# Softmax attention of an encoder layer: from queries on the partitions to keys on the partitions, with every low half of the probabilities on VectorE

## The chip, the cores and the metric

The kernel runs on one core of a Trainium2 chip. The metric is the device time of one execution in microseconds (us), the median of several runs. Five engines run their own instruction streams and wait for each other on semaphores: TensorE (PE; its weight loads are PEld), VectorE (DVE), ScalarE (ACT), GpSimd (POOL) and SyncE (SP), which here only issues DMAs.

## The reference, cut to what matters

A hybrid encoder layer: one input projection, an mLSTM branch and an attention branch side by side, gates, and output projections. Only the attention differs between the two kernels. There are two sequences, of 1024 and of 512 tokens, 16 query heads of 64 channels and 4 key/value heads:

```python
def attend(qb):
    sc = jnp.einsum('bqkgd,bskd->bkgqs', qb, ka) * scale
    pr = jax.nn.softmax(sc, axis=-1)
    return jnp.einsum('bkgqs,bskd->bqkgd', pr, va)
...
y_a = (att * jax.nn.silu(z_a.astype(f32))).astype(x.dtype) @ w_ao
```

All of it is float32. The kernel reaches that with float32r matmuls on operands that are split into a rounded high half and the rest, the low half.

## The kernel before, in words

Four stages follow one another, each closed by a barrier of all engines: `project`, `attend`, `mlstm`, `finish`. The projection has stored, per head, a "stack" of 128 rows by 1536 tokens: for a query head the 64 high rows above the 64 low rows, for a key head the high rows twice in one stack and the low rows twice in another. The values lie as 64 high and 64 low columns per token.

`attend` works in units of one head and one tile of 128 queries. TensorE makes the scores with the queries on the output's partitions and up to 1024 keys along the row (L1862, two matmuls per 512 keys). VectorE takes the row maximum (L1799), ScalarE makes the exponents and their row sums (L1830), VectorE inverts the sums (L1803), GpSimd multiplies the probabilities by them (L1783). TensorE then transposes the probabilities, 128 by 128 at a time (L1871), so that keys lie on the partitions; ScalarE copies the transposed tile to a rounded high half (L1840) and VectorE subtracts to get the low half (L1809). After four units (a chunk of 512 queries) TensorE multiplies by the values (L1886), two matmuls per tile of 128 keys; ScalarE, VectorE and GpSimd fold the two halves of the result, add them and apply the gate, and SP stores the chunk (L1768).

The order on every engine is a sorted table of numbers (`attention_plan`), played by `over_turns` as a loop over the four key/value heads. Loads are doubled: half of an iteration, two heads, is a slot, and SP issues the next slot's queries and keys (L1750, L1753), then its values and gates (L1762, L1764), on its one queue, in the same program order as the stores.

Of the kernel before, what the change touches and what calls it, by code (L numbers as in the profile page):

```python
# [4 lines left out]
F32 = mybir.dt.float32  # L5
# [6 lines left out]
P = 128  # L12
# [4 lines left out]
CH = 512  # L17
# [59 lines left out]


def over_turns(eng, steps, step, count, ticks):

    first, last = (int(f(t for t, _, _ in steps) // ticks) for f in (min, max))
    order = sorted((t % ticks, t // ticks, kind, n) for t, kind, n in steps)

    def ticks_of(i):
        for _, late, kind, n in order:
            turn = i - int(late)
            if not isinstance(turn, int) or 0 <= turn < count:
                step(kind, n, turn)  # L90

    start = max(last, 1)
    for i in range(first, start):
        ticks_of(i)
    with eng.Fori(start, count + first) as i:
        ticks_of(i)
    for i in range(count + first, count + last):
        ticks_of(i)
# [1524 lines left out]
NU = TT  # L1623
HEADS_IT = 4
UIT = NU * HEADS_IT
NCI = HEADS_IT * NCH
FLIPS = 3
QUARTERS = 4


def keys_of(q_tile):

    at = 0
    for n in SEQS:
        if q_tile * P < at + n:
            return at // P, n // P
        at += n


def attention_units():  # L1640

    units, groups = [], 0
    for hd in range(HEADS_IT):
        for q in range(NU):
            first, n = keys_of(q)
            units.append((hd, q, first, n, list(range(groups, groups + n // 4))))
            groups += n // 4
    return units, groups


def attention_plan():

    plan = {e: [] for e in ("sp", "pool", "act", "dve", "pe")}

    def at(engine, tick, kind, n):
        plan[engine].append((tick, kind, n))

    for m, (_, _, _, _, gs) in enumerate(attention_units()[0]):
# [6 lines left out]
        for i in range(len(gs)):  # L1665
            at("act", m + HIGH_AT[i], "high", (m, i))
            at("dve", m + LOW_AT[i], "low", (m, i))
    for ci in range(NCI):
        done = 4 * ci + 3 + FLIP_AT
        for q in range(QUARTERS):  # L1670
            at("pe", done + VALUE_AT + q, "values", (ci, q))
        at("act", done + FOLD_AT, "fold", ci)
        at("dve", done + ADD_AT, "add", ci)
        at("pool", done + GATE_AT, "gate", ci)
        at("sp", done + 7, "store", ci)
    half = UIT // 2
    for slot in range(2):
        at("sp", (slot - 1) * half + 1, "load q and k", slot)
        at("sp", (slot - 1) * half + FLIP_AT + 7, "load v and gate", slot)
    return plan  # L1680


MAX_AT, EXP_AT, INV_AT, NORM_AT, FLIP_AT = 0.6, 1.05, 1.7, 2.0, 3.4
HIGH_AT, LOW_AT = (3.9, 3.95), (4.0, 4.05)
VALUE_AT, FOLD_AT, ADD_AT, GATE_AT = 2.0, 5.2, 5.4, 5.65


def attend(nc, p_feat, stacks, v_stacks, g_att):

    with Scope(nc, "t") as sc:  # L1690
        units, groups = attention_units()
        plan = attention_plan()

        q_t = [sc.sb(f"q{s}", [P, 2, T], F32R) for s in range(2)]
        k_t = [sc.sb(f"k{s}", [P, 2, T], F32R) for s in range(2)]
        v_t = [sc.sb(f"v{s}", [P, TT, P], F32R) for s in range(2)]
        gate = [sc.sb(f"gate{s}", [DA, 2, T]) for s in range(2)]
        prob = [sc.sb(f"prob{r}", [P, SEQS[0]]) for r in range(3)]
        pt_hi = [sc.sb(f"pt_hi{b}", [P, SEQS[0] // P, CH], F32R) for b in range(2)]
        pt_lo = [sc.sb(f"pt_lo{b}", [P, SEQS[0] // P, CH], F32R) for b in range(2)]  # L1700
        low = [sc.sb(f"low{b}", [DA, CH]) for b in range(2)]
        att = [sc.sb(f"att{b}", [DA, CH]) for b in range(2)]
        ident = sc.sb("ident", [P, P])
        nmax, rsum = sc.sb("nmax", [P, 4]), sc.sb("rsum", [P, 2, 4])
        scr = [sc.pb(f"scr{b}", [P, SEQS[0]]) for b in range(2)]
        flip = [sc.pb(f"flip{b}", [P, 4, P]) for b in range(FLIPS)]
        out = sc.pb("out", [P, CH])

        ident_made = sc.sem("ident_made")
        qk_loaded = sc.sems("qk_loaded", 2)  # L1710
        vg_loaded = sc.sems("vg_loaded", 2)
        scored = sc.sem("scored")
        max_made = sc.sem("max_made")
        exp_made = sc.sems("exp_made", 2)
        inv_made = sc.sem("inv_made")
        normed = sc.sem("normed")
        flipped = sc.sems("flipped", 3)
        hi_made, lo_made = sc.sems("hi_made", FLIPS), sc.sems("lo_made", FLIPS)
        multiplied = sc.sem("multiplied")
        low_made = sc.sem("low_made")  # L1720
        summed = sc.sem("summed")
        gated, stored = sc.sem("gated"), sc.sems("stored", 2)


        before, per_slot = [], [0, 0, 0]
        for m, u in enumerate(units):
            before.append(per_slot[m % 3])
            per_slot[m % 3] += len(u[4])


        per_bank = [len(range(b, groups, FLIPS)) for b in range(FLIPS)]

        def place(m, i):

            return (slice(None), slice(4 * i, 4 * i + 4), slice((m % 4) * P, (m % 4 + 1) * P))

        nc.all_engine_barrier()
        with nc.Block() as block:

            @block.sync  # L1740
            def _(sp):
                def step(kind, n, g):
                    first = isinstance(g, int) and g == 0
                    if kind == "load q and k":
                        s = n
                        if not first:

                            sp.wait_ge(scored, CREDIT + g * UIT - (1 - s) * (UIT // 2))
                        hd = g * HEADS_IT + 2 * s
                        sp.dma_start(q_t[s][:].bitcast(F32), stacks[bass.ds(hd, 2)].rearrange("n p t -> p n t"))\  # L1750
                            .then_inc(qk_loaded[s], 16)
                        for part in range(2):
                            sp.dma_start(k_t[s][:, part:part + 1, :].bitcast(F32),  # L1753
                                         stacks[bass.ds(g + HA + part * KVA, 1)].rearrange("n p t -> p n t"))\
                                .then_inc(qk_loaded[s], 16)
                    elif kind == "load v and gate":
                        s = n
                        if not first:

                            sp.wait_ge(gated, CREDIT + g * NCI - (1 - s) * (NCI // 2))  # L1760
# [11 lines left out]
                for b in range(2):  # L1772
                    sp.wait_ge(stored[b], CREDIT + 16 * KVA * NCI // 2)
# [20 lines left out]
            def _(dve):  # L1794
                def step(kind, n, g):
# [15 lines left out]
                    elif kind == "add":  # L1811
                        dve.wait_ge(low_made, CREDIT + g * NCI + n + 1)
                        dve.wait_ge(stored[n % 2], CREDIT + 16 * (g * (NCI // 2) + n // 2))
                        if n % (NCI // 2) == 0:
                            dve.wait_ge(vg_loaded[n // (NCI // 2)], CREDIT + 32 * (g + 1))
# [440 lines left out]
```

## Time and profile before

| what | us |
|---|---|
| median of 3 runs (lowest, highest) | 2480.33 (2478.17, 2481.52) |
| span of the profiled execution, first to last instruction | 2479.4 |
| first load of the attention stage issued | 1263.70 |
| last gate product of that stage begun | 1778.60 |
| PE busy in the whole span | 2293.3 |
| DVE busy | 1598.3 |
| ACT busy | 1221.5 |
| POOL busy | 1143.1 |

The profiled execution is one run; its span leaves out what lies ahead of the first instruction and behind the last, and the page gives no other time for it. The shares of busy time are averages over four stages with different limits, so for this change only the stretch of the attention is read.

### The profile page before, as it was taken

The numbers are of one execution on the slowest core, as the hardware profiler recorded it, in microseconds if no ns is written. First come the engines' busy times: TensorE is split into PE (matmuls) and PEld (weight loads), VectorE is DVE, ScalarE is ACT, GpSimd is POOL, SyncE is SP. The second block draws the span as 40 slices with busy tenths as digits, with TensorE's granted clock in tenths as the row PEclk, the third lists the DMA queues.
The fourth block names the chain that finished last, engine by engine and source line by source line (L and its number), as shares of the span: only waits on it lengthen the run. The fifth ranks groups of instructions, "written<-read, shape, count | busy, mean of one in ns | idle before, by whom it ended". The sixth has DMA issues, their size and how long they took to land. (4 is left out here: it accounts for less than half of the span.)

```text
span 2479.4 us, 38165 instructions
## 1 busy us (share of the span) xinstructions
PE 2293.3 (92%) x14261; PEld 2105.2 (85%) x14261; DVE 1598.3 (64%) x2159; ACT 1221.5 (49%) x1956; POOL 1143.1 (46%) x626
## 2 busy tenths in 40 slices
PE   5999999999999999999969998989689995999998
PEld 5999999999999999999957777777578884888887
DVE  5566786767657667776548887888588872113222
ACT  4234653455533564345437887878578762220121
POOL 1455555545345545655437777777400003443420
PEclk9999999999999999999989999999899997999999
DMA  3334444465634444444352322321245525663332
GB/s 129 120 117 150 132 156 150 140 215 180 223 120 137 138 133 148 151 155 159 115 178 86 94 92 82 94 71 33 61 149 165 160 78 186 221 208 99 126 120 85
DMA packets 203457, 331.88 MB, mean 134 GB/s; under 512 B 10288, under 2 KB 96144, under 8 KB 203280
## 3 DMA queue, kind: packets, MB, share of 16 engines
q1 hardware_dynamic: 177712, 275.57, 34.2%
q10 hardware_dynamic: 25568, 54.01, 5.8%
q8 instruction: 104, 1.70, 0.3%
q14 instruction: 73, 0.60, 0.1%
HBM read 223.18 MB, written 106.37 MB: 133 GB/s over the span
## 5 line engine op out<-in xcount | busy, mean ns | idle before, releaser
L623 POOL TENSOR_TENSOR a_w_lo<-a_raw,a_w_hi 128x1024 fp32r<-128x1024 f32 (+1 forms) x152 | 394.3, 2595 | 321.6 <-ACT a_w_hi L960 321.4
L1082 PE MATMUL a_acc<-a_w_hi,a_act_hi 128*128 128x256 f32 (+1 forms) x1512 | 435.1, 288 | 11.2 <-DVE a_stage L794 8.5
L1083 PE MATMUL a_acc<-a_w_lo,a_act_hi 128*128 128x256 f32 (+1 forms) x1512 | 430.6, 285 | 0.0
L1084 PE MATMUL a_acc<-a_w_hi,a_act_lo 128*128 128x256 f32 (+1 forms) x1512 | 430.5, 285 | 0.0
L1082 PE MATMUL a_acc<-a_act_hi,a_w_hi 128*128 128x384 f32 x1120 | 381.7, 341 | 16.4 <-DVE a_stage L794 12.1
L1084 PE MATMUL a_acc<-a_act_hi,a_w_lo 128*128 128x384 f32 x1120 | 376.0, 336 | 0.0
L1083 PE MATMUL a_acc<-a_act_lo,a_w_hi 128*128 128x384 f32 x1120 | 375.8, 336 | 0.0
L1783 POOL TENSOR_TENSOR t_prob<-t_prob,t_rsum 128x1024 f32<-128x1024 f32 (+1 forms) x192 | 308.2, 1609 | 126.0 <-DVE t_rsum L1803 126.0
L960 ACT ACTIVATE a_w_hi<-a_raw 128x1024 fp32r<-128x1024 f32 (+1 forms) x190 | 201.4, 1060 | 330.8 <-PE a_acc L1084 324.0
L1082 PEld LDWEIGHTS a_acc<-a_w_hi,a_act_hi 128*128 128x128 f32 x1512 | 292.3, 193 | 13.1 <-issue 9.6
L1083 PEld LDWEIGHTS a_acc<-a_w_lo,a_act_hi 128*128 128x128 f32 x1512 | 292.2, 193 | 0.0
L1084 PEld LDWEIGHTS a_acc<-a_w_hi,a_act_lo 128*128 128x128 f32 x1512 | 292.1, 193 | 0.0
L794 DVE TENSOR_TENSOR a_stage<-a_parts,a_acc 128x768 f32<-128x768 f32 (+2 forms) x152 | 144.2, 948 | 164.1 <-PE a_acc L1084 163.8
L1082 PEld LDWEIGHTS a_acc<-a_act_hi,a_w_hi 128*128 128x128 f32 x1120 | 211.4, 189 | 20.8 <-issue 15.9
L2086 POOL TENSOR_TENSOR f_w_lo<-f_raw,f_w_hi 128x512 fp32r<-128x512 f32 x48 | 63.7, 1357 | 354.1 <-ACT f_w_hi L2102 354.1
L1799 DVE TENSOR_REDUCE t_nmax<-t_scr 128x1 f32<-128x1024 f32 (+1 forms) x192 | 199.4, 1039 | 35.7 <-PE t_scr L1862 35.5
L1809 DVE TENSOR_TENSOR t_pt_lo<-t_flip,t_pt_hi 128x512 fp32r<-128x512 f32 x320 | 206.9, 680 | 18.3 <-issue 10.3
L1862 PE MATMUL t_scr<-t_k,t_q 128*128 128x512 f32 x640 | 185.8, 406 | 29.7 <-DMA t_k<-stacks 19.5
L1830 ACT ACTIVATE t_prob<-t_scr,t_nmax 128x1024 f32<-128x1024 f32 (+1 forms) x192 | 187.5, 977 | 49.1 <-DVE t_nmax L1799 33.5
L1083 PEld LDWEIGHTS a_acc<-a_act_lo,a_w_hi 128*128 128x128 f32 x1120 | 211.5, 189 | 0.0
L1084 PEld LDWEIGHTS a_acc<-a_act_hi,a_w_lo 128*128 128x128 f32 x1120 | 211.2, 189 | 0.0
L1871 PE MATMUL t_flip<-t_ident,t_prob 128*128 128x128 f32 x1280 | 183.6, 277 | 25.5 <-DVE t_pt_lo L1809 25.3
(217 smaller groups left out, 5045.5 us busy)
## 6 DMA issues: line engine op xcount, KB each, us to landing
a_raw<-w_in SPq DMA_DIRECT2D x56, 1024.0 KB, 5.3
p_feat<-a_stage ACTq DMA_DIRECT2D x40, 768.0 KB, 4.3
stacks<-a_guest SPq DMA_DIRECT2D x72, 256.0 KB, 2.7
a_raw<-w_in SPq DMA_DIRECT2D x32, 512.0 KB, 4.7
p_tok<-a_stage ACTq DMA_DIRECT2D x20, 768.0 KB, 3.6
t_q<-stacks SPq DMA_DIRECT2D x8, 1536.0 KB, 6.5
t_k<-stacks SPq DMA_DIRECT2D x16, 768.0 KB, 8.9
m_raw<-p_feat SPq DMA_DIRECT2D x24, 512.0 KB, 4.0
```

What stands on the lines that cost most here:

```text
L623: nc.gpsimd.tensor_sub(slot_of(w_lo, r, b), weights_of(r, b), slot_of(w_hi, r, b).bitcast(F32))\
L794: ins = nc.vector.tensor_add(out, known[:, :, skip:], a[:, :, skip:])
L960: nc.scalar.activation(slot_of(w_hi, r, b), weights_of(r, b), ACT.Copy).then_inc(hi_made, 1)
L1082: nc.tensor.matmul(out, s_hi, m_hi, start=begin, stop=False)
L1083: nc.tensor.matmul(out, s_hi, m_lo, start=False, stop=False)
L1084: last = nc.tensor.matmul(out, s_lo, m_hi, start=False, stop=end)
L1783: nc.gpsimd.tensor_mul(prob[n % 3][:, 0:w], prob[n % 3][:, 0:w], rsum[:, 1, n % 4:n % 4 + 1].to_broadcast([P, w])).then_inc(normed, 1)
L1799: nc.vector.tensor_reduce(out=nmax[:, n % 4:n % 4 + 1], in_=scr[n % 2][:, 0:w], axis=AX.X, op=ALU.max, negate=True).then_inc(max_made, 1)
L1809: nc.vector.tensor_sub(pt_lo[b][place(m, i)], flip[x % FLIPS][:], pt_hi[b][place(m, i)].bitcast(F32)).then_inc(lo_made[x % FLIPS], 1)
L1830: nc.scalar.activation(prob[n % 3][:, 0:w], scr[n % 2][:, 0:w], ACT.Exp, bias=nmax[:, n % 4:n % 4 + 1], accum_out=rsum[:, 0, n % 4:n % 4 + ...
L1862: ins = nc.tensor.matmul(scr[n % 2][:, i * CH:(i + 1) * CH], q_t[s][:, hd % 2, q * P:(q + 1) * P], k_t[s][:, part, keys], start=(part == 0 ...
L1871: ins = nc.tensor.transpose(flip[x % FLIPS][:, j, :], prob[n % 3][:, (4 * i + j) * P:(4 * i + j + 1) * P], ident[:])
```

## The change

Only `attend`, its tables and its scratch memory change. The scores are now made with the keys on the output's partitions (128 keys by 512 queries), so no transpose follows. A step is a pair of key tiles for a chunk of 512 queries: 10 pairs per head, 160 in all. The row maximum, which lies across partitions in that layout, is found ahead of time from separate score matmuls, `peak`, that use the keys' high half and have queries on the partitions. It is transposed on VectorE in blocks of 32, sent to DRAM and fetched back as one row of the operand `q_high`, where a row of ones in `k_low` subtracts it inside the matmul. The sums of the probabilities come out of the value matmuls, through columns of ones in `v_high`; they go to DRAM, come back over 128 partitions, are inverted on VectorE, go to DRAM again and come back copied to 64 partitions; GpSimd normalises and gates at the end. The value matmuls are three per key tile where they were two. The code is written out in full instead of looped. The low halves are one subtraction per pair on VectorE; the table `POOL_PAIRS`, which could give some to GpSimd, is empty.

```diff
-        at("pe", m, "scores", m)
-        at("dve", m + MAX_AT, "maximum", m)
-        at("act", m + EXP_AT, "exponent", m)
-        at("dve", m + INV_AT, "invert", m)
-        at("pool", m + NORM_AT, "normalise", m)
-        at("pe", m + FLIP_AT, "transpose", m)
...
+HEADS_SLOT = 2
+NSLOT = HA // HEADS_SLOT
+CHUNKS = (2, 0, 1)
...
+POOL_PAIRS = ()
+LEAD, VALUE_AT = 6, 2.5
...
+        at("pe", t - LEAD + 0.35, "peak", t)
+        at("dve", t - LEAD + 0.8, "maximum", t)
+        at("pe", t, "scores", t)
+        at("act", t + 0.4, "exponent", t)
+        at("act", t + 0.85, "high", t)
+        at("pool" if t in POOL_PAIRS else "dve", t + 1.3, "low", t)
+        at("pe", t + VALUE_AT, "values", t)
+        if i == count - 1:
+            at("dve", t - LEAD + 0.9, "turn maximum", ci)
+            at("sp", t - LEAD + 1.3, "send max", ci)
+            at("sp", t - LEAD + 2.1, "fetch max", ci)
+            done = t + VALUE_AT
+            at("act", done + 0.6, "fold", ci)
+            at("sp", done + 0.9, "send sums", ci)
+            at("sp", done + 1.7, "fetch sums", ci)
+            at("dve", done + 2.5, "invert", ci)
+            at("sp", done + 2.7, "send inverse", ci)
+            at("sp", done + 3.5, "fetch inverse", ci)
+            at("pool", done + 4.4, "normalise", ci)
+            at("pool", done + 4.5, "gate", ci)
+            at("sp", done + 5.5, "store", ci)
+    for s in range(NSLOT):
+        at("sp", (s - 1) * SLOT_PAIRS + 0.5 if s else -2 * LEAD, "load q and k", s)
+        at("sp", (s - 1) * SLOT_PAIRS + VALUE_AT + 5.9 if s else -LEAD, "load v and gate", s)
...
+                        sp.dma_start(k_high[b][:].bitcast(F32), stacks[HA + kv]).then_inc(head_loaded[b], 16)
+                        sp.dma_start(q_full[b][:, 0, :].bitcast(F32), stacks[hd]).then_inc(head_loaded[b], 16)
+                        sp.dma_start(k_low[b][0:DA, :].bitcast(F32), stacks[HA + KVA + kv, 0:DA, :]).then_inc(low_loaded[b], 16)
+                        sp.dma_start(q_high[b][0:DA, :, :].bitcast(F32),
+                                     stacks[hd:hd + 2, 0:DA, :].rearrange("n p t -> p n t")).then_inc(low_loaded[b], 16)
+                        sp.dma_start(q_full[b][:, 1, :].bitcast(F32), stacks[hd + 1]).then_inc(rest_loaded[b], 16)
...
+                        for dst, cut in ((v_high, slice(0, DA)), (v_low, slice(DA, P))):
+                            sp.dma_start(dst[b][:, :, 0:DA].bitcast(F32), v_stacks[:, kv, cut].rearrange("(t p) d -> p t d", p=P))\
...
+                        sp.wait_ge(max_turned, CREDIT + n + 1)
+                        sp.dma_start(peaks[n], nmax_t[:, n % 2, :]).then_inc(max_sent[n % 2], 16)
...
+                        sp.wait_ge(max_sent[n % 2], landed(n))
...
+                        if i == 0:
+                            pe.wait_ge(max_loaded[ci % 2], landed(ci))
+                        if n >= 2:
+                            pe.wait_ge(exp_made, CREDIT + n - 1)
```

On SP's queue, where the next slot's queries and keys are issued, in the kernel before (`t_q`, `t_k` are the operands, `g_att` the stored chunk):

```order
L1750 DMA t_q0<-stacks 128x2x1536
L1753 DMA t_k0<-stacks 128x1536 x2
L1768 DMA g_att<-t_att1 64x512
L1768 DMA g_att<-t_att0 64x512
L1768 DMA g_att<-t_att1 64x512
L1762 DMA t_v0<-v_stacks 128x12x128
L1764 DMA t_gate0<-p_feat 64x2x1536
```

Only stores stand behind the loads, and no engine waits for those soon. On the same queue after the change, at the load of the third slot (`peaks` and `sums` are the new scratch tensors, `t_nmax_t` the turned maxima, the write to `t_q_high1` from `peaks` is "fetch max"):

```order
L1782 DMA sums<-t_inv 128x4
L1764 DMA peaks<-t_nmax_t 128x32
L1745 DMA t_k_high0<-stacks 128x1536
L1746 DMA t_q_full0<-stacks 128x1536
L1747 DMA t_k_low0<-stacks 64x1536
L1748 DMA t_q_high0<-stacks 64x2x1536
L1750 DMA t_q_full0<-stacks 128x1536
L1787 DMA t_spread0<-sums 64x512
L1771 DMA t_q_high1<-peaks 1x16x32
```

The five loads now stand between a chunk's "send max" and its "fetch max". Further on, at the load of that slot's values and gates:

```order
L1776 DMA sums<-t_num1 1x512
L1757 DMA t_v_high0<-v_stacks 128x12x64
L1757 DMA t_v_low0<-v_stacks 128x12x64
L1760 DMA t_gate0<-p_feat 64x2x1536
L1791 DMA g_att<-t_att0 64x512
L1779 DMA t_tot<-sums 128x4
L1782 DMA sums<-t_inv 128x4
L1764 DMA peaks<-t_nmax_t 128x32
L1787 DMA t_spread1<-sums 64x512
L1771 DMA t_q_high1<-peaks 1x16x32
```

Here the three loads stand between "send sums" and "fetch sums" of one chunk, and "send max" of a later chunk comes behind "send inverse", which needs those fetched sums. On VectorE, where one chunk's maxima end and another's sums are inverted:

```order
L1841 TENSOR_REDUCE t_nmax<-t_top 128x1
L1850 STREAM_TRANSPOSE t_nmax_t<-t_nmax 128x32
L1859 RECIPROCAL t_inv<-t_tot 128x4
L1853 TENSOR_TENSOR t_p_lo1<-t_prob1,t_p_hi1 128x1024
L1844 TENSOR_REDUCE t_nmax<-t_top 128x2
```

VectorE's inversion, which waits for the fetched sums, stands ahead of the next low half and the next maximum.

## Rows read from the trace of the kernel before

**Rows 1.** Busy time of each engine in 60 us of the attention.

```profile
core 0: us, PE busy (x) PEld busy (x) DVE busy (x) ACT busy (x) POOL busy (x), PEclk, DMA share, GB/s
1304.00:1364.00 60.00, 56.24 (x320) 45.64 (x318) 52.92 (x95) 47.96 (x94) 45.53 (x30) 1.00 0.28 90
```

**Rows 2.** Longest wait of TensorE's matmuls from 1284 to 1772 us: total, times, longest.

```profile
PE t_flip L1871 <- DVE t_pt_lo L1809: 25.3, 30, 1.2
```

**Rows 3.** Timeline of TensorE: start us, duration, instruction.

```profile
1392.41 0.40 PE L1886 MATMUL t_out<-t_pt_lo,t_v 128*128 128x512 f32 x1
1392.64 0.39 PE L1862 MATMUL t_scr<-t_k,t_q 128*128 128x512 f32 x1
```

**Rows 4.** Timeline of VectorE: the row maxima of two units of 1024 keys.

```profile
1404.49 1.21 DVE L1799 TENSOR_REDUCE t_nmax<-t_scr 128x1 f32<-128x1024 f32 x1
1406.87 1.21 DVE L1799 TENSOR_REDUCE t_nmax<-t_scr 128x1 f32<-128x1024 f32 x1
```

**Rows 5.** Durations by line, in ns: lowest, median, highest, first and last start, forms.

```profile
L1830 ACT ACTIVATE t_prob<-t_scr,t_nmax x192: 678/1115/1128, 1277.5 to 1768.4; 128x1024 f32<-128x1024 f32 x128, 128x512 f32<-128x512 f32 x64
L960 ACT ACTIVATE a_w_hi<-a_raw x190: 1041/1062/1088, 22.3 to 1242.3; 128x1024 fp32r<-128x1024 f32 x180, 128x1056 fp32r<-128x1056 f32 x10
L769 DVE TENSOR_TENSOR a_w_lo<-a_raw,a_w_hi x38: 1211/1226/3231, 56.6 to 1239.2; 128x1024 fp32r<-128x1024 f32 x36, 128x1056 fp32r<-128x1056 f32 x2
L2125 DVE TENSOR_TENSOR f_act_lo<-f_act_raw,f_act_hi x4: 2291/2317/2349, 2066.5 to 2080.8; 128x1024 fp32r<-128x1024 f32 x4
L1788 POOL TENSOR_TENSOR t_att<-t_att,t_gate x48: 1254/1286/1293, 1303.6 to 1778.6; 64x512 f32<-64x512 f32 x48
```

**Rows 6.** Timeline of SP's queue around one load of queries and keys.

```profile
1391.65 0.41 SPq L1750 DMA_DIRECT2D t_q<-stacks  x1
1395.71 0.51 SPq L1768 DMA_DIRECT2D g_att<-t_att  x1
```

**Rows 7.** Landings: the second t_k issue (1392.7), the store at 1395.71, the next store (1405.7).

```profile
t_k<-stacks SPq DMA_DIRECT2D x1, 768.0 KB, 10.3
g_att<-t_att SPq DMA_DIRECT2D x1, 128.0 KB, 7.7
g_att<-t_att SPq DMA_DIRECT2D x1, 128.0 KB, 2.2
```

**Rows 8.** Two-microsecond stretches: load of queries and keys, then of values, then of gates.

```profile
1335.00:1337.00 2.00, 2.00 (x13) 1.65 (x12) 2.00 (x4) 1.49 (x3) 1.12 (x2) 1.00 0.98 409
1359.00:1361.00 2.00, 2.00 (x14) 1.77 (x13) 1.73 (x5) 1.55 (x4) 1.39 (x2) 1.00 0.96 282
1363.00:1365.00 2.00, 1.86 (x11) 1.39 (x10) 1.74 (x3) 1.98 (x5) 1.13 (x2) 1.00 0.90 181
```

**Rows 9.** SP's queue at the load of values and gates, and the gate load's landing.

```profile
1417.07 0.58 SPq L1762 DMA_DIRECT2D t_v<-v_stacks  x1
1417.86 0.71 SPq L1764 DMA_DIRECT2D t_gate<-p_feat  x1
...
t_gate<-p_feat SPq DMA_DIRECT2D x1, 768.0 KB, 8.3
```

**Rows 10.** SP's queue at the stage's start, and that gate load's landing.

```profile
1263.70 0.37 SPq L1750 DMA_DIRECT2D t_q<-stacks  x1
1265.87 5.62 SPq L1764 DMA_DIRECT2D t_gate<-p_feat  x1
...
t_gate<-p_feat SPq DMA_DIRECT2D x1, 768.0 KB, 16.1
```

**Rows 11.** TensorE after a gap, and one microsecond behind it with its granted clock.

```profile
1520.00 2.07 PE L1862 MATMUL t_scr<-t_k,t_q 128*128 128x512 f32 x4 [4.16 <-ACT t_prob L1830]
...
1523.00:1524.00 1.00, 1.00 (x3) 0.71 (x3) 0.81 (x3) 1.00 (x2) 0.52 (x1) 0.50 0.00 0
```

**Rows 12.** End of the stage: the last gate product; landing of small reads elsewhere.

```profile
1778.60 1.25 POOL L1788 TENSOR_TENSOR t_att<-t_att,t_gate 64x512 f32<-64x512 f32 x1 [2.30 <-DVE t_att L1816]
...
DMA to landing us min/median/max: 1.6/1.6/1.6
```

More of the change, by code:

```diff
@@ L76, in make_identity @@
                             base=0, pattern=[[-1, P]], channel_multiplier=1).then_inc(sem, 1)
[L79 to L98, printed above, removed]
 def product(nc, pe, out, stat_hi, stat_lo, mov_hi, mov_lo, before_k=None):
@@ L1668, in attention_plan @@
[L1668 to L1679, printed above, removed]
@@ L1680, in attention_plan @@
-    return plan
[L1683 to L1688, printed above, removed]
+    for t, (hd, c, ci, first, i, count) in enumerate(attention_pairs()):
+        at("pe", t - LEAD + 0.35, "peak", t)
[19 more added lines that the diff above has]
+            at("sp", done + 5.5, "store", ci)
@@ L1690, in attend @@
+    for s in range(NSLOT):
+        at("sp", (s - 1) * SLOT_PAIRS + 0.5 if s else -2 * LEAD, "load q and k", s)
+        at("sp", (s - 1) * SLOT_PAIRS + VALUE_AT + 5.9 if s else -LEAD, "load v and gate", s)
+    for steps in plan.values():
+        steps.sort(key=lambda step: step[0])
+    return plan
+def attend(nc, p_feat, stacks, v_stacks, g_att, peaks, sums):
     with Scope(nc, "t") as sc:
-        units, groups = attention_units()
+        pairs = attention_pairs()
         plan = attention_plan()
-        q_t = [sc.sb(f"q{s}", [P, 2, T], F32R) for s in range(2)]
@@ L1726, in attend @@
[L1726 to L1735, printed above, removed]
+        q_full = [sc.sb(f"q_full{s}", [P, 2, T], F32R) for s in range(2)]
+        q_high = [sc.sb(f"q_high{s}", [P, 2, T], F32R) for s in range(2)]
+        k_high = [sc.sb(f"k_high{s}", [P, T], F32R) for s in range(2)]
@@ new lines, in attend @@
+        num = [sc.sb(f"num{b}", [P, CH]) for b in range(NUMS)]
+        spread = [sc.sb(f"spread{b}", [DA, CH]) for b in range(2)]
+        att = [sc.sb(f"att{b}", [DA, CH]) for b in range(2)]
+        tot, inv = (sc.sb(n, [P, 2, CH // P]) for n in ("tot", "inv"))
+        nmax, nmax_t = (sc.sb(n, [P, 2, BLOCK]) for n in ("nmax", "nmax_t"))
+        top = sc.pb("top", [P, 2, CH])
+        scr = [sc.pb(f"scr{b}", [P, 2, CH]) for b in range(2)]
+        out = [sc.pb(f"out{b}", [P, CH]) for b in range(2)]
@@ new lines, in await_low, with pool_steps_before, chunk_cut @@
+        def await_low(eng, t):
+            if t in POOL_PAIRS:
+                eng.wait_ge(lo_pool, CREDIT + sum(n <= t for n in POOL_PAIRS))
+            else:
+                eng.wait_ge(lo_dve, CREDIT + sum(n not in POOL_PAIRS for n in range(t + 1)))
+        pool_order = [(kind, n) for _, kind, n in plan["pool"]]
+        def pool_steps_before(what, kind, n):
+            return sum(k == what for k, _ in pool_order[:pool_order.index((kind, n))])
+        def chunk_cut(c):
+            return slice(c * CH, (c + 1) * CH)
```

356 lines of the change are left out of this document (189 added, 167 removed).

## The prediction

> **What bounds the kernel now.** I read the stretches of the attention first, then the waits, the timelines of TensorE and VectorE, and last SP's queue. In 60 us of the attention TensorE is busy for 56.24 and VectorE for 52.92 [rows 1]: both are nearly full, the long wait of TensorE's matmuls is for VectorE's low halves, 25.3 us in all [rows 2], and a unit of 1024 keys takes 2.38 us, from one row maximum to the next [rows 4]. So the stage is bound by compute on two engines. No DMA ends a wait there: the loads are issued half an iteration ahead, and behind them on SP's queue stand only stores.
>
> The stage runs from the first load's issue at 1263.70 [rows 10] to the last gate product's end at 1779.85 [rows 12] and its store, 2.2 us more [rows 7]: 518.4 us. Everything else is unchanged, so I price the new stage against these 518.4.
>
> **TensorE.** A pair needs two matmuls of 512 columns for the peak, four for the scores, six for the values: 12, against 8 such plus 8 transposes before. Starts are 0.23 us apart [rows 3], which makes 2.76 us a pair; I call that a tick. 160 ticks are 441.6 us. The peaks run six pairs ahead, so seven peaks (7 x 0.46 = 3.2 us) fall into the start: 438.4 us remain. A head is 27.6 us of that, where 518.4/16 = 32.4 us went by before, start and end in it: on the compute alone the change would gain.
>
> **VectorE and ScalarE.** VectorE has a maximum of 1024 (1.21, [rows 4]) and one low half of 1024 from two SBUF operands (1.23, the same form at L769 [rows 5]) per pair, 2.44 us, plus two tiny operations per chunk. ScalarE has an exponent (1.12) and a copy (1.06), 2.18 [rows 5], and a fold per chunk. Both lie under the tick of 2.76. GpSimd has two products of 1.29 a chunk [rows 5], 2.6 us in 9.2.
>
> VectorE's low half can be slowed, though. L2125 is the same subtraction and took 2.32 us four times while GpSimd's L2086 worked beside it, against 1.23 [rows 5]. I charge one such collision a chunk, 1.1 us, which VectorE's 0.3 us a tick over 3.3 ticks just absorbs.
>
> **The maximum's round trip.** PE executes scores k, peak k+6, values k-2 in tick k. The last peak of a chunk of four pairs ends 1.4 us into its tick; its maximum waits behind a low half and is done some 0.4 us into the next tick. Scores of that chunk's first pair stand three ticks behind the peak, so 2 x 2.76 = 5.5 us are left for the turn, "send max" and "fetch max". A small DMA lands in 1.6 [rows 12] to 2.2 us [rows 7], SP issues one in 0.4 to 0.5 [rows 6], and a "send inverse" stands ahead of it: about 1.7 + 2 x 1.9 = 5.5. That is no slack at all. I charge 10 us over the 18 such chunks that no load touches, between 0 and 30.
>
> **The loads ahead of "fetch max".** This is the term that decides. A store that SP issued at 1395.71, 4 us behind a load of queries and keys, landed after 7.7 us where the next took 2.2 [rows 7]: at 1403.4, when the last key load (1392.7 + 10.3) had just landed. The stores behind the five other such loads were late in the same way. So a transfer waits for all bytes issued ahead of it on SP's queue.
>
> The same position holds a load from the second slot on, seven times. From the tick's start: the maximum is turned at 0.5, "send inverse" and "send max" are issued by 1.65, then five loads, then "fetch max". The load of 3.15 MB took 11.4 us from first issue to last landing here (1391.65 to 1403.0, [rows 6, 7]). Now it is 3.54 MB, of which 1.18 MB go to 64 partitions. Queries and keys moved at 409 GB/s, the gates, which also go to 64 partitions, at 181 [rows 8]. So 2.36/0.409 + 1.18/0.181 = 5.8 + 6.5 us is the slow bound, 5.8 + 2.9 the fast one; beside the transfer, the 11.4 hold 3.7 us over 3.15/0.409 = 7.7, and a small DMA alone 2.2, so 10.9 to 16.0 in all. I take 13.0. "Fetch max" lands 0.4 later, at 15.0; the scores needed it at 5.5. TensorE, whose queue holds that wait ahead of everything else, stands still for 9.5 us (7.4 to 12.5).
>
> **The loads ahead of "fetch sums".** Six ticks later come values and gates, behind "send sums" of the chunk before. They took 9.1 us from first issue to landing [rows 9]. The bytes stay, but a value piece shrinks from 512 to 256 bytes and their number doubles: nothing more if bytes count, 0.79 MB/0.282 = 2.8 us more if pieces do [rows 8]. I take 10.5, first issue 1.65 into the tick, so "fetch sums" lands at 12.4. VectorE has stood at the inversion since then, with the low halves and maxima of TensorE's next steps behind it; SP stands at "send inverse", with the "send max" of a chunk whose scores are due 4 ticks = 11.0 us into this count. Inverse, two issues, "send max" landing (2.0), "fetch max" (2.0): 17.2. The stall is 6.2 us (4.8 to 7.6), seven times.
>
> **What the clock adds.** After an idle of 4.16 us TensorE resumed at 1520.0 and at 1523 to 1524 its clock still was 0.50, the level of 1.2 GHz [rows 11]; half of the 4 us and a little more is 2.25 us lost. Fourteen stalls of that length or more: 31.5 us, between 0 (hidden in waits) and 56.
>
> **Start and end.** The first "send max" stands behind all of slot 0's loads. The first 4.72 MB landed 18.3 us after the first issue (1265.87 + 16.1, [rows 10]). Now 5.11 MB: 1.0 for bytes, 1.8 for 64 partitions (0 to 3.6), 1.4 for small pieces (0 to 2.8): 22.5, and "fetch max" after it: the first scores start at 25 (21.5 to 28). At the end come the last pair's exponent, high and low half (1 us uncovered), fold, four DMAs in a row, two products and the store: 15 us (13 to 18).
>
> **Sum.** 25 + 438.4 + 7 x 9.5 + 7 x 6.2 + 31.5 + 10 + 15 = 629.8, so +111.4 on 518.4. On the span of 2479.4 and the 0.9 us between it and the median of the runs: 2592 us, slower. The bounds of all terms one way give 21.5 + 438.4 + 50 + 34 + 0 + 0 + 13 = 557 (+39, 2519) and 28 + 438.4 + 87 + 53 + 56 + 30 + 18 = 710 (+192, 2672).
>
> **Rivals.** *Faster: small transfers pass the loads.* "Fetch max" is 16 pieces of 128 bytes and could run beside the loads where a store of 64 rows could not. Then no slot stalls: 24 + 438.4 + 10 + 10 = 482, 2479.4 + 0.9 - 36 = 2444. It decides once the two stalls of a slot and their clock cost less than (518.4 - 482)/7 = 5.2 us together, where I have 20. The late stores speak against it; that no piece so small ran behind a load speaks for keeping it. Chance 0.14. Beside it stands a page of the Trainium skill, "DMA: Bandwidth & Descriptors", section "Queues, rings and completion order": a copy is split over up to 16 rings of its issuer's row, each consumed in order, and a later copy on fewer rings can complete earlier. By that rule a fetch on few rings still waits for those rings' backlog, and the trace's late stores agree.
>
> *Short stalls.* Loads at the fast bound and no loss by the clock: 2519, or 2530 with some chain loss. Chance 0.13.
>
> *VectorE becomes the bound.* If every low half took the 2.32 us of L2125, a tick would be 1.21 + 2.32 = 3.53 and 160 of them 565 us, 126 more; the round trips get 1.5 us more room a stall in exchange: 20 less over the 14, and the clock's loss is partly covered, 15 less. 2592 + 91 = 2683. It needs GpSimd busy during most low halves, and it works 2.6 us in 9.2. Chance 0.05. The Trainium skill's page "SBUF — State Buffer", section "SBUF: two separate sides", has the rule: a VectorE operation with two SBUF inputs and a GpSimd operation exclude each other for the whole instruction. The rows of L2125 agree; by the rule alone VectorE pays where they meet, which is one collision a chunk as charged.
>
> *Slow small DMAs.* Many of the new ones have 128 pieces of 16 or 128 bytes, and no row shows those. At 2.7 us each the round trip overruns by 1.6 us and "send inverse" holds it further: some 3 us on 18 chunks instead of 0.6, about 2640. Chance 0.08.
>
> That VectorE makes all low halves is certain from the order; no step of that kind stands on GpSimd.
>
> **How the numbers follow.** The forecast has 0.60, its own range is 2540 to 2650. Leaving out the faster rival and the top of the VectorE case, 2490 to 2680 holds eight in ten. Slower by over 0.2% (5 us, about what these runs can tell from no change): 0.60 + 0.13 + 0.05 + 0.08 = 0.86, less a little for a case between; faster 0.14; between 0.02.
>
> **What would show it.** In the profile after: a gap in TensorE of 7 to 12 us once per slot ahead of a scores matmul, ended by a DMA into `t_q_high`; a second of 5 to 8 us six ticks on, with VectorE waiting for `t_tot`; landings of those fetches far over 2 us at the loads and near 2 elsewhere; the clock at 0.50 behind the gaps; ticks of 2.76 between. It is wrong if the fetches land in 2 us beside a load, if the stall is shorter than 3 us, or if the ticks between slots are not near 2.76.

## The result and the profile after

The kernel before took 2479.25 us on this chip (2477.08 to 2481.52, four runs), the changed one 2615.47 us (2613.63 to 2618.86, four runs). The ratio is 1.0547, with a 95% interval of 1.0532 to 1.0562: 136 us slower. The forecast was 2592 in a range of 2490 to 2680.

The first lines of the page of the changed kernel:

```profile
span 2614.0 us, 35137 instructions
...
PE 2319.1 (89%) x13621; PEld 2114.8 (81%) x13621; DVE 1594.1 (61%) x1830; ACT 1191.7 (46%) x1572; POOL 926.8 (35%) x484
```

Read by itself, that looks like a kernel in which nothing is wrong: TensorE is busy for 89% of the span. The view of the attention alone tells another story. Here is one window from the first scores to the last values, in the columns of [rows 1]:

```profile
1289.00:1897.00 608.00, 478.44 (x1907) 377.57 (x1908) 407.27 (x407) 357.92 (x367) 140.81 (x92) 0.88 0.35 81
```

TensorE was busy for 56.24 of 60 us in [rows 1]; now it is busy for 478 of 608 and stands still for 130. The granted clock is 0.88 over the stretch. The waits from 1290 to 1900 us say for whom it stands still (total, times, longest):

```profile
ACT t_prob L1868 <- PE t_scr L1911: 215.0, 134, 25.6
DVE t_nmax L1841 <- PE t_top L1895: 126.5, 30, 16.2
...
PE t_scr L1909 <- DMA t_q_high<-peaks: 91.4, 11, 14.4
...
DVE t_inv L1859 <- DMA t_tot<-sums: 45.1, 16, 5.7
PE t_top L1895 <- DVE t_nmax L1841: 34.3, 13, 4.9
```

Where [rows 2] had thirty waits of at most 1.2 us for VectorE, TensorE now waits 91.4 us for "fetch max" (eleven times, up to 14.4) and 34.3 for maxima that VectorE makes late, because VectorE itself waits 45.1 us for "fetch sums". The two waits of TensorE are 125.7 of its 130 us of idle time. That ScalarE's and VectorE's waits here are longer, and for TensorE, is only the echo of that.

The timeline of TensorE shows the pair of gaps that each slot has (start, duration, instruction, idle time before it and what ended it). At the other five loads from the third slot on the first gap is 12.5 to 14.4 us, at the second slot's load 7.85; the second gap is 3.5 to 4.9 in all seven:

```profile
1380.17 0.79 PE L1909 MATMUL t_scr<-t_q_full,t_k_high 128*128 128x512 f32 x1 [13.50 <-DMA t_q_high<-peaks]
1413.70 1.22 PE L1895 MATMUL t_top<-t_k_high,t_q_full 128*128 128x512 f32 x2 [4.68 <-DVE t_nmax L1841]
```

SP's queue ahead of the first of them, which answers to [rows 6]:

```profile
1362.59 0.43 SPq L1764 DMA_DIRECT2D peaks<-t_nmax_t  x1
1363.07 0.43 SPq L1745 DMA_DIRECT2D t_k_high<-stacks  x1
...
1365.69 0.74 SPq L1750 DMA_DIRECT2D t_q_full<-stacks  x1
1366.53 0.49 SPq L1787 DMA_DIRECT2D t_spread<-sums  x1
1367.07 0.65 SPq L1771 DMA_DIRECT2D t_q_high<-peaks  x1
```

"Fetch max" is issued at 1367.07, behind five loads, and the scores that need it start at 1380.17, 13 us later. The landings (KB, us from issue) of the last load and of the transfer between the two say the same:

```profile
t_q_full<-stacks SPq DMA_DIRECT2D x1, 768.0 KB, 15.0
...
t_spread<-sums SPq DMA_DIRECT2D x1, 128.0 KB, 14.5
```

1365.69 + 15.0 = 1380.7 and 1366.53 + 14.5 = 1381.0: both land with the scores' start, and half a microsecond or more behind it. Over the stage the same fetch of `t_spread` has a median of 3.3 us. At the second gap "fetch sums" took 6.8 us where its median is 2.1. Last, stretches of two microseconds inside the first gap and behind it, to be held against [rows 8]:

```profile
1368.00:1370.00 2.00, 0.00 (x0) 0.00 (x0) 0.25 (x1) 0.00 (x0) 0.00 (x0) 0.77 1.02 421
...
1372.00:1374.00 2.00, 0.00 (x0) 0.00 (x0) 0.00 (x0) 0.00 (x0) 0.00 (x0) 0.50 1.02 209
...
1376.00:1378.00 2.00, 0.00 (x0) 0.00 (x0) 0.00 (x0) 0.00 (x0) 0.00 (x0) 0.50 0.93 175
...
1384.00:1386.00 2.00, 2.00 (x6) 1.52 (x6) 1.58 (x2) 0.39 (x1) 0.00 (x0) 0.50 0.32 67
1386.00:1388.00 2.00, 2.00 (x10) 1.68 (x9) 0.65 (x1) 1.07 (x2) 0.00 (x0) 0.96 0.00 0
```

The first column behind the length is TensorE, the last three are the granted clock, the DMA engines' share and GB/s. The engines are full from 1368 to 1378; 421 GB/s fall to 209 and 175 once the pieces for 64 partitions move. And the clock that fell to 0.50 (1.2 GHz) during the idle time is still there for the first 6 us of work.

### The profile page after: what moved, and what is told of

Read it like the earlier page. It is cut to its first block and busy times, and to the rows that moved or that the text cites. A ratio compares the mean times of both kernels' runs of the same rounds, so it can differ in the third digit from the quotient of the medians.

```text
span 2614.0 us, 35137 instructions
## 1 busy us (share of the span) xinstructions
PE 2319.1 (89%) x13621; PEld 2114.8 (81%) x13621; DVE 1594.1 (61%) x1830; ACT 1191.7 (46%) x1572; POOL 926.8 (35%) x484
## 5 line engine op out<-in xcount | busy, mean ns | idle before, releaser
L1060 PE MATMUL a_acc<-a_act_hi,a_w_hi 128*128 128x384 f32 x1120 | 381.9, 341 | 16.7 <-DVE a_stage L772 12.4
L1868 ACT ACTIVATE t_prob<-t_scr 128x1024 f32<-128x1024 f32 x160 | 164.5, 1028 | 217.9 <-PE t_scr L1911 215.0
L1816 POOL TENSOR_TENSOR t_att<-t_num,t_spread 64x512 f32<-64x512 f32 x48 | 67.6, 1409 | 491.8 <-issue 428.1
L1841 DVE TENSOR_REDUCE t_nmax<-t_top 128x1 f32<-128x1024 f32 x128 | 155.8, 1217 | 131.8 <-PE t_top L1895 131.6
L1853 DVE TENSOR_TENSOR t_p_lo<-t_prob,t_p_hi 128x1024 fp32r<-128x1024 f32 x160 | 219.1, 1369 | 27.2 <-ACT t_p_hi L1873 25.6
L1909 PE MATMUL t_scr<-t_q_full,t_k_high 128*128 128x512 f32 x320 | 134.1, 419 | 94.8 <-DMA t_q_high<-peaks 94.7
L601 POOL TENSOR_TENSOR a_w_lo<-a_rest,a_w_hi 128x1024 fp32r<-128x1024 f32 (+1 forms) x38 | 104.2, 2743 | 223.5 <-ACT a_w_hi L938 223.5
```

Of the source, the lines that this page charges most:

```text
L601: nc.gpsimd.tensor_sub(slot_of(w_lo, r, b), weights_of(r, b), slot_of(w_hi, r, b).bitcast(F32))\
L1060: nc.tensor.matmul(out, s_hi, m_hi, start=begin, stop=False)
L1841: nc.vector.tensor_reduce(out=nmax[:, ci % 2, i:i + 1], in_=top[:].rearrange("p a b -> p (a b)"), axis=AX.X, op=ALU.max, negate=True).then ...
L1853: nc.vector.tensor_sub(p_lo[n % RINGW][:], prob[n % RINGP][:], p_hi[n % RINGW][:].bitcast(F32))\
L1868: nc.scalar.activation(prob[n % RINGP][:], scr[n % 2][:], ACT.Exp).then_inc(exp_made, 1)
L1909: nc.tensor.matmul(scr[n % 2][:, j, :], k_high[b][:, keys], q_full[b][:, hd % 2, chunk_cut(c)], start=True, stop=False)
```

## The experiments

Each ratio is against the kernel before, run beside it on the same chip. The runs were made in four rounds on four chips, where the kernel before took 2480 to 2482 us; "less" and "more" in us are against the changed kernel's 2615.5 or an earlier run, often on another chip, so a few us of such a difference can't be told from none.

**Is it SP's queue, or the DMA engines?** My theory was that a small transfer waits for the bytes issued ahead of it on its own queue. Two kernels issue loads from ScalarE's queue instead, one the queries and keys, one the values and gates:

```diff
-        at("sp", (s - 1) * SLOT_PAIRS + 0.5 if s else -2 * LEAD, "load q and k", s)
+        at("act", (s - 1) * SLOT_PAIRS + 0.5 if s else -2 * LEAD, "load q and k", s)
...
-        at("sp", (s - 1) * SLOT_PAIRS + VALUE_AT + 5.9 if s else -LEAD, "load v and gate", s)
+        at("act", (s - 1) * SLOT_PAIRS + VALUE_AT + 5.9 if s else -LEAD, "load v and gate", s)
```

> The five loads of queries and keys are issued by ScalarE's queue at the same tick instead of SP's. Theory (order on one queue): the fetch of the maximum no longer waits for the load; of 13.5 us gap and some 2.8 us at the low clock per slot about 2 us stay, seven slots: 2515 us (2500 to 2545). Rival 1 (the 16 engines' bandwidth, whatever queue the bytes come from): the fetch still lands with the load, 2610 to 2620. Rival 2 (VectorE's low halves are the loss): no change, 2615.

> Only the three loads of values and gates go to ScalarE's queue. Theory: the second gap of a slot (4.7 us, and some 1.7 us at the low clock) goes, the first stays: 7 x 6.4 = 45 us less, 2570 us (2560 to 2585). Rival 1 (shared bandwidth): 2610 to 2620. Rival 2 (VectorE): 2615.

Queries and keys on ScalarE's queue: 2584.58 us, ratio 1.0412 (1.0382 to 1.0442), 31 less than the changed kernel. Values and gates there: 2609.8, ratio 1.0514 (1.0454 to 1.0574), 6 less, but its two runs are 12 us apart (2603.98 and 2615.61), so no gain is shown; the second gap shrank from 4.7 to about 3 us. Neither theory's number came: the gap did not vanish, and it did not stay. The first gap in the first of the two:

```profile
1369.88 0.80 PE L1911 MATMUL t_scr<-t_q_full,t_k_high 128*128 128x512 f32 x1 [9.60 <-DMA t_q_high<-peaks]
```

and the landings of what SP issued while the loads ran from the other queue (the loads were issued at 1355.26 to 1357.48, "send max" at 1356.27):

```profile
t_spread<-sums SPq DMA_DIRECT2D x1, 128.0 KB, 6.7
sums<-t_inv SPq DMA_DIRECT2D x1, 2.0 KB, 7.6
peaks<-t_nmax_t SPq DMA_DIRECT2D x1, 16.0 KB, 11.3
```

A transfer of 16 KB, with only a send of 2 KB ahead of it on its queue, landed after 11.3 us (7.9 to 11.3 at the six loads from the third slot on, against a median of 1.9). So the delay doesn't need the same queue: small transfers are held up while a load from another queue is in flight. The Trainium skill's page "DMA: Bandwidth & Descriptors", section "Issuing engines are not separate DMA queues", says that transfers run on the same 16 engines whoever issued them; the rows agree. Another queue gave back 31 of 136 us.

The move changed more than the queue, though. ScalarE issues the loads 1 us ahead of "send max" at the slot shown, and SP issues "fetch max" only once that has landed (1356.27 + 11.3 = 1367.6):

```profile
1355.26 0.33 ACTq L1860 DMA_DIRECT2D t_k_high<-stacks  x1
...
1356.27 0.43 SPq L1755 DMA_DIRECT2D peaks<-t_nmax_t  x1
...
1367.62 0.67 SPq L1762 DMA_DIRECT2D t_q_high<-peaks  x1
```

In the changed kernel "send max" goes 0.5 us ahead of the loads and lands after 1.5 us. So a late send took the place of a late fetch, and the 31 us are not a clean price of the order on SP.

> All loads on ScalarE's queue, none on SP's. The two single moves gave 31 and 6 us. If what is left is sharing of the 16 engines, the two add: 2578 us (2565 to 2590). If it is SP's queue after all, where the other load still stood, much more: under 2540.

Both together: 2577.74, ratio 1.0393 (1.0372 to 1.0413). That is 38 less, near the 31 and 6 added, and only 7 less than with queries and keys moved alone, which the two intervals do not tell apart. TensorE's waits for "fetch max" and for maxima still come to 67.4 and 29.6 us when SP carries no load at all.

**Which bytes?** This kernel leaves out the pieces for 64 partitions (`t_k_low` and the low rows of `t_q_high`) from the third slot on, so six slots compute with the low halves of earlier heads:

```diff
+                        if n < 2:
+                            sp.dma_start(k_low[b][0:DA, :].bitcast(F32), stacks[HA + KVA + kv, 0:DA, :]).then_inc(low_loaded[b], 16)
...
-                            pe.wait_ge(low_loaded[b], CREDIT + 32 * (use + 1))
+                            pe.wait_ge(low_loaded[b], CREDIT + 32)
```

> From the third slot on the loads into 64 partitions (k_low and q_high's upper rows, 1.18 MB of 3.54) are left out, so those slots compute with old low halves of the keys and old queries there; all else stays. Theory (the stall is the drain of the bytes ahead, and these bytes move at half the rate): the first gap of slots 2 to 7 shrinks from 13.5 to about 7 us: 6 x 6.5 = 39 less, 2576 us (2565 to 2590). If bytes counted alike whatever their partitions, a third of 13 us: 6 x 4.3 = 26 less, 2589. Rival (a fixed wait): 2615.

2566.97, ratio 1.0341 (1.0311 to 1.0371): 48 us less, 8 per slot. 1.18 MB of the 3.54 go, a third of the bytes, but the first gap falls by more than half, from 13.50 to 6.00:

```profile
1372.37 0.80 PE L1910 MATMUL t_scr<-t_q_full,t_k_high 128*128 128x512 f32 x1 [6.00 <-DMA t_q_high<-peaks]
```

At 409 GB/s [rows 8] those bytes would take 2.9 us, at the 175 to 209 of the profile after 5.6 to 6.7. The slow bound of the forecast was the right one. Without those pieces the load's rate does not fall: 378 and 402 GB/s in the two stretches from 1366 to 1370 us.

**Does VectorE matter?** Every third low half goes back to GpSimd:

```diff
-POOL_PAIRS = ()
+POOL_PAIRS = tuple(range(0, NPAIR, 3))
```

> Every third pair's low half is made by GpSimd instead of VectorE. Theory (the queue's order): no gain, 2610 to 2640, slower if GpSimd's 2.6 us a subtraction comes late for the values. Rival 2 (VectorE's 160 low halves are the loss): a third of them off VectorE, 30 us or more faster, under 2585.

2612.96, ratio 1.0527 (1.0496 to 1.0557): within 3 us of the changed kernel. That is a balance of two effects, though. TensorE's waits for "fetch max" and for maxima fell from 91.4 and 34.3 to 83.0 and 19.8 us, and a new one for GpSimd's low halves took the gain back (waits from 1290 to 1900 us):

```profile
PE t_out L1926 <- POOL t_p_lo L1809: 24.2, 14, 3.6
```

So the run does not show the loss that rival 2 expected, but neither does it show that VectorE's load is without effect on the gaps.

**Does more lead for the maxima fill the gap?** The peaks run ten pairs ahead instead of six, with four semaphores for the fetches in flight:

```diff
-LEAD, VALUE_AT = 6, 2.5
+LEAD, VALUE_AT = 10, 2.5
...
-        max_sent, max_loaded = sc.sems("max_sent", 2), sc.sems("max_loaded", 2)
+        max_sent, max_loaded = sc.sems("max_sent", 2), sc.sems("max_loaded", 4)
```

> LEAD goes from 6 to 10 pairs (and four semaphores in turn instead of two for the fetched maxima, which the longer lead needs); queue and loads as they are. Theory (small transfers are late while a load is in flight, by queue or by engine, and the round trip has no slack): scores no longer wait for the maximum at a load, but VectorE still stands at the inversion behind the load and holds the peaks and values: of the first gap's 13.5 us some 5.5 stay, of the second's 4.7 nearly all; 7 x 9.5 = 66 less, 2549 us (2530 to 2575). If slack of the maximum were all: 2615 - 7 x 23 = 2455.

2604.7, ratio 1.0501 (1.048 to 1.0522): 11 less, where 66 were expected. The gap went elsewhere:

```profile
1388.46 1.22 PE L1895 MATMUL t_top<-t_k_high,t_q_full 128*128 128x512 f32 x2 [13.79 <-DVE t_nmax L1841]
```

and in its waits, from 1290 to 1900 us:

```profile
DVE t_inv L1859 <- DMA t_tot<-sums: 146.1, 23, 15.3
```

The scores no longer wait for "fetch max", but "fetch sums" of another chunk is just as late behind the same load, VectorE stands at the inversion 146 us instead of 45, and the maxima queued behind it come late. The lead of one chain doesn't help while the other has none. So the next kernel gives both lead, and puts the loads behind a fetch instead of ahead of it:

```diff
-            at("dve", done + 2.5, "invert", ci)
+            at("dve", done + 6.5, "invert", ci)
...
-        at("sp", (s - 1) * SLOT_PAIRS + 0.5 if s else -2 * LEAD, "load q and k", s)
-        at("sp", (s - 1) * SLOT_PAIRS + VALUE_AT + 5.9 if s else -LEAD, "load v and gate", s)
+        at("sp", (s - 1) * SLOT_PAIRS + 1.3 if s else -2 * LEAD, "load q and k", s)
+        at("sp", (s - 1) * SLOT_PAIRS + VALUE_AT + 8.8 if s else -LEAD, "load v and gate", s)
```

("Send inverse" to "store" move by the same four ticks.)

> As lead10, with the inversion of the sums and what follows it four ticks later, and the two loads 0.8 and 2.9 ticks later, each just behind a fetch of a maximum. Theory: nothing that TensorE or VectorE needs soon is in flight with a load; both gaps and the low clock behind them go, a slot takes 55 to 58 us where it took 79: 2615 - 7 x 22 = 2461 us (2445 to 2480), under the kernel with queries on the partitions. Rival (loads slow the small transfers wherever they stand, or GpSimd holds VectorE): 2520 or more.

2538.03, ratio 1.0226 (1.0209 to 1.0243): 77 us less than the changed kernel, 77 more than expected. The time lies in the rival's "2520 or more". Three of the waits from 1290 to 1850 us:

```profile
ACT t_num L1878 <- POOL t_att L1816: 81.3, 21, 11.8
...
PE t_top L1895 <- DVE t_nmax L1841: 44.8, 24, 5.9
DVE t_inv L1859 <- DMA t_tot<-sums: 40.8, 8, 11.0
```

Now a fold waits for a buffer that a chunk, inverted later, still holds.

**Is it the place in SP's queue alone?** The changed kernel with one number changed, so that the load stands behind "fetch max" rather than ahead of it:

```diff
-        at("sp", (s - 1) * SLOT_PAIRS + 0.5 if s else -2 * LEAD, "load q and k", s)
+        at("sp", (s - 1) * SLOT_PAIRS + 1.2 if s else -2 * LEAD, "load q and k", s)
```

> Only the load of queries and keys moves, from 0.5 to 1.2 ticks into the slot, behind the fetch of the maximum that it stood ahead of. Theory: that gap goes; the next one comes at the fetch of sums at tick 3.2 behind the load, which holds the inversion, SP's next send and the scores of tick 6: about 9 us where 13.5 were. 7 x 5 = 35 less, 2580 us (2565 to 2600). Rival (a gap that does not depend on what stands behind the load): 2610 to 2620.

2568.42, ratio 1.0355 (1.0334 to 1.0376), 47 us less for one number. The two gaps at the same slot are now 7.61 and 5.43 us, both ended by late maxima, where 13.5 and 4.7 stood:

```profile
1374.17 1.22 PE L1895 MATMUL t_top<-t_k_high,t_q_full 128*128 128x512 f32 x2 [7.61 <-DVE t_nmax L1844]
...
1399.11 1.22 PE L1895 MATMUL t_top<-t_k_high,t_q_full 128*128 128x512 f32 x2 [5.43 <-DVE t_nmax L1841]
```

The load delays the next chunk's "fetch sums" instead: VectorE's wait for them is 94.4 us (1290 to 1850), where the changed kernel has 45.1.

**What is left with lead and place right?** Six fold buffers instead of three, then besides them the nine load pieces spread one every two ticks, then besides that a semaphore of their own for the gates (TensorE had waited for them with the values), then the last chunks without the delay of four ticks:

```diff
-RINGP, RINGW, NUMS = 4, 4, 3
+RINGP, RINGW, NUMS = 4, 4, 6
...
+        for i in range(9):
+            at("sp", (s - 1) * SLOT_PAIRS + 1.3 + PIECES_AT[i] if s else (-2 * LEAD if i < 6 else -LEAD), "load", (s, i))
...
-                                .then_inc(v_loaded[b], 16)
+                                .then_inc(gate_loaded[b], 16)
...
+            late = 4 if t < 146 else 0
```

> As lead10_late, with six buffers for the chunk sums (NUMS) instead of three. In lead10_late a slot still takes 67 us; ScalarE's copy of the output waits for GpSimd's product of three chunks before, 81 us in all, since the sums' round trip stands behind a load and the product comes late. Theory: those waits go, 6 of the 12 us that a slot still loses; VectorE's wait for the fetched sums, 41 us in all, stays: 2538 - 7 x 6 = 2496 us (2483 to 2515). Rival (the copy's wait is covered by the other): 2530 to 2540.

> As late_nums6, with the eight loads of a slot (the query load into 64 partitions split in two) spread over it, one every two ticks behind a fetch, in the same queue and with the same bytes. Theory (what costs is the length of the stretch in which small transfers stand behind bytes): no piece holds them for more than some 4 us, which the slack covers; a slot takes 56 to 59 us: 2465 us (2450 to 2482), below the kernel with queries on the partitions. Rival (bytes in flight cost what they cost, wherever they stand): within 10 us of late_nums6.

> As the kernel with the loads spread out, but the gates have a semaphore of their own, for which only GpSimd waits; TensorE waits for the two value pieces alone. In the run before TensorE waited 20.8 us in six waits of 3.1 to 3.8 us for the gates, and the granted clock fell behind most of them (0.83 to 0.97 in six stretches of 20 us, some 12 us in all). If the transfer of the gates was the last thing that ends a wait there: 2534 - 21 - 12 = about 2501 us (2495 to 2515). If the values land as late as the gates, or the wait for a maximum simply takes its place: 2525 to 2534.

> The same, and the chunks that end in the last 14 pairs are inverted and finished without the four ticks of delay. The run with the loads spread out has 34 us between the last values on TensorE (1796) and the last store (1830), in which chunk after chunk goes through SP's queue, where the forecast for the end of the changed kernel was 15. If the delay makes that tail, 15 us less than the run beside it: about 2486 us (2480 to 2500). If the tail is set by the round trips through SP, which stay as many, the same within 5 us.

In this order: 2548.92 (ratio 1.0282, 1.0264 to 1.0299), 2533.93 (1.0223, 1.0206 to 1.024), 2528.42 (1.0197, 1.0178 to 1.0216), 2529.29 (1.0198, 1.0181 to 1.0215). All four came out above what I had expected, the last two where the rival readings had put them. More buffers cost 11 us: the fold's wait went, VectorE's for "fetch sums" grew from 40.8 to 89.1 over the same stretch. Spreading the pieces gave 15 back and ended the long gaps. The waits with the pieces spread, from 1290 to 1840 us:

```profile
DVE t_inv L1864 <- DMA t_tot<-sums: 36.2, 23, 11.2
PE t_out L1931 <- DMA t_gate<-p_feat: 20.8, 6, 3.8
...
PE t_scr L1914 <- DMA t_q_high<-peaks: 10.6, 17, 1.3
```

and with the gates apart:

```profile
DVE t_inv L1865 <- DMA t_tot<-sums: 48.9, 32, 11.2
PE t_top L1901 <- DVE t_nmax L1847: 21.0, 13, 3.0
PE t_scr L1915 <- DMA t_q_high<-peaks: 13.9, 21, 1.4
PE t_top L1901 <- DVE t_nmax L1850: 8.5, 11, 1.5
```

The wait for the gates is gone and 5.5 us with it at most (the two intervals overlap), not 33: waits for maxima of 3 us at most took most of its place. The last kernel's end did shorten, from 32 us between the last values and the last store's issue (1792.16 and 1824.20) to 14 (1811.46 and 1825.84), but its last values came 19 us later. In its waits stands what moved:

```profile
PE t_out L1933 <- DVE t_p_lo L1860: 14.3, 2, 8.7
```

Two low halves are late there, behind inversions that wait for their sums again (for 9.94 us at 1787.92 and 6.08 at 1807.82). What the delay took from the end it had given in the steps before. So these kernels stay 47 to 48 us above the one before.

## Why the prediction came out right

**Sign and place.** Slower, with two gaps in each slot at the two places named: a scores matmul behind "fetch max", and six ticks on a peak behind VectorE at the inversion. The ticks between are 2.72 us (the peaks at 1400.38 and 1403.10) where 2.76 was forecast, the clock is at 0.50 behind the gaps. The first gap is above the 7 to 12 us that were to show, the second, 3.5 to 4.9, below the 5 to 8. None of the three signs that would have made it wrong came.

**The sum, term by term.** The stage runs from the first load at 1264.01 to the last gate product's end at 1912.11 and its store: about 650 us, forecast 629.8.

| term | forecast | measured | from |
|---|---|---|---|
| start | 25 | 24.9 | first scores at 1288.86 |
| matmuls at the full clock | 438.4 | 444 | 478.4 busy less the clock's share, 1 us outside the window |
| first gap, 7 x 9.5 | 66.5 | 91.4 | waits for "fetch max", 11 |
| second gap, 7 x 6.2, and 10 for the round trip | 53.4 | 34.3 | waits for maxima, 13 |
| clock | 31.5 | 35.5 | busy time x (1 - granted clock), 2 us stretches from 1288 to 1900 |
| end | 15 | 14 | last values to the last gate product |

4 more us of the idle time fall to shorter waits. The terms come to 648, where the stage before took 516 by the same two marks [rows 10, 12]. Of the 134.6 us between the two spans 132 are thus the stage's; 0.6 more lie between it and the next stage's first matmul (16.0 after, 15.4 before) and 2 elsewhere.

**The term that was mis-sized** is the drain of queries and keys: "I take 13.0", in bounds of 10.9 to 16.0. The last load is issued at 1365.69 and lands 15.0 later, 17.6 us from the first issue at 1363.07 (14.5 to 19.6 at the seven loads), outside the upper bound; the gap came to 13.50 instead of 9.5 (7.4 to 12.5). The run without the pieces for 64 partitions shows why: those pieces cost 8 us a slot with all that follows, where I had bounded their transfer by 2.9 and 6.5. At [rows 8] I had the rate, 181 GB/s, in hand for the gates, and took a value between the bounds although nothing in the trace spoke for the fast one. That rate gives 16.0; where the 1.6 us above it come from stays open. (The low bound of the whole range also took 50 for 7 x 7.4 = 51.8.)

**The second gap went by another path** than the one it was priced by. The drain was sized right: "fetch sums" lands at 1411.2, 10.4 us behind the first issue at 1400.76, where the forecast has 12.4 - 1.65 = 10.75. From there the forecast counted on through inverse, "send max" and "fetch max" to scores that would wait for it, 6.2 us. No scores waited for that fetch. What TensorE waited for, 4.68 us, was a peak's place behind VectorE, which made a low half and a maximum as soon as it was past the inversion:

```profile
1411.22 0.18 DVE L1859 RECIPROCAL t_inv<-t_tot 128x4 f32<-128x4 f32 x1 [5.03 <-DMA t_tot<-sums]
1411.32 1.19 DVE L1853 TENSOR_TENSOR t_p_lo<-t_prob,t_p_hi 128x1024 fp32r<-128x1024 f32 x1
1412.43 1.21 DVE L1841 TENSOR_REDUCE t_nmax<-t_top 128x1 f32<-128x1024 f32 x1
```

The place was forecast, with VectorE at the inversion; the step that set its price was not the one that ended the wait. And of the 10 us for round trips without a load 7 came at most (3.4 and 3.5 of the two waits lie outside the fourteen gaps). The errors of the two gap terms have opposite signs, +24.9 and -19.1. That the total came within 24 us of 2592 is to that extent luck.

**The step that was wrong in kind** is "a transfer waits for all bytes issued ahead of it on SP's queue". It nearly held in the changed kernel, where all loads are on SP's queue: the scores behind "fetch max" start 0.4 to 1.6 us ahead of the last load's landing at five of the seven loads and 0.2 to 0.3 behind it at two. So the fetch can pass the last of the bytes, but it never passed the load. As a rule of one queue it is too narrow: from another queue the loads still delayed a 16 KB transfer by 6 to 9 us, and with both loads moved the two waits keep 97 of their 125.7 us. That the rest is the 16 DMA engines being full (a share of 1.02 in the gap) is the reading of these rows; no run had such a load in flight with the engines free.

**The rivals.** Small transfers do not pass the loads: the one that had the wrong sign is refuted by the 11 to 14 us from each "fetch max" at a load to its scores. Short stalls are refuted by the same rows. VectorE is not the bound: it is busy for 407 of the 608 us, and the low halves took a median of 1.23 us; only the longest, 2.36, is as [rows 5] had it for L2125. Slow small transfers are refuted, too: "fetch sums" has a median of 2.1 us, "send max" 1.8, "send inverse" 1.4.

**Where the compute gain went.** The forecast held 27.6 us a head against 32.4, 77 us in all, but the 32.4 had start, end and idle time in it. From its first scores to its last values the stage before looks like this:

```profile
1274.20:1777.18 502.98, 462.55 (x2560) 373.20 (x2560) 427.01 (x751) 387.74 (x751) 366.75 (x239) 0.98 0.27 81
```

TensorE was busy for 462.6 us, 455 at the full clock when reckoned as in the table, where the changed kernel has 444. So the gain on TensorE's own work is 11 us; anything more would have to come out of the 40 us of idle time that the stage before had. The change has no longer any slack between a maximum and the scores that need it, and each transfer of the round trip passes through a queue and engines that a slot's load fills for 10 to 20 us. The stage before had such loads as well, but no small transfer that compute waited for [rows 6, 7].

**What is left in the last kernels.** With the gates apart the same stretch, from first scores to last values, is 6 us shorter than in the kernel before, with as much idle time:

```profile
1295.81:1792.55 496.74, 455.34 (x1901) 357.85 (x1899) 407.77 (x403) 357.56 (x367) 139.40 (x88) 0.98 0.40 98
```

So what puts this kernel 47 us above the one before lies outside that stretch. The first scores come 31.8 us behind the first load, where they came 10.5 behind it; the next stage's first matmul comes after 46.8 us without one, where 18.1 stood (and 30.1 in the changed kernel). The start holds the ten peaks that run ahead, one every 2.54 us; the end holds the delay of four ticks, without which the last kernel had 28.9 us there. The lead and the delay that closed the gaps are paid at the stage's two ends.

**What stays open.** The 41 us of idle time in that stretch are in waits of 3 us at most. SP, which issues in order, stands 167.6 us there at stores that wait for GpSimd's gate product, and what is queued behind a store waits too; that this is what holds "fetch sums" was read from the trace only, and stores on another queue were not tried. Nor was a kernel with a shorter start and end beside closed gaps, so that the change can be faster at all is not shown.

## What to carry to other kernels

When a change replaces on-chip work by a round trip through memory, look first at what else the DMA engines move in that moment, on any queue: the price of the trip is not its own 2 us, but the drain of the largest load that it can meet, here 11 to 14 us for a "fetch max". Lead has to be given to every round trip at once, and the loads cut and spread, since lead for one of them only moved the gap to the other. Lead is not free, either: it lengthens the stage's start and end. A load's drain is priced by the rate of its slowest pieces, here those for 64 partitions. And a gain in compute is read over the same stretch before and after: a share per head with start and end in it promised 77 us where 11 were to be had.

## What the runs showed of the hardware

- A "send max" of 16 KB on SP's queue took 7.9 to 11.3 us beside a load of 3.54 MB from ScalarE's queue, where its median was 1.9. I had expected another queue to be nearly free of the delay.
- Pieces for 64 partitions moved at 175 to 209 GB/s, those for 128 at 421 in the same load; with the former left out the load stayed at 378 to 402. The Trainium skill's page "SBUF — State Buffer", section "Door 1: The DMA port swizzle", ties a transfer's rate to the ports that its partitions reach; half the rate on half the partitions agrees.
- The value pieces with 256 bytes each, alone in flight, landed after 3.7 to 4.0 us for 384 KB in the kernel with the pieces spread, against 4.2 for 384 KB of keys in longer pieces there. But those keys go to 64 partitions, where the rate was half, and 768 KB of keys for 128 partitions landed after 4.5; what the shorter pieces cost is not shown.
